# One phase for the second block's projections, head norms, rotation and recurrence

## What was changed

`latent_attention` up to its attention, and `lru` up to its norm, become one function `second_block` with one phase. The products keep their shapes. TensorE's order is: latents, x, turn of the latents, q, k and v, both gates, g, turn of q, turn of k; the g chunks move behind the gates in `K.chunks`. ScalarE alone empties all banks and computes the squares of the norms; VectorE computes the sines first, then scales the latents, convolves, normalises and rotates q and k over both tiles at once, and then does the recurrence. Attention and its norm come after the phase, then the norm of the recurrence.

```diff
-def latent_attention(K, HT, YT):
...
+def second_block(K, HT, YT):
...
+    uses = [("low", c, t) for c in range(2) for t in range(2)]
+    uses += [("x", c, o) for c in range(2) for o in range(2)]
+    uses += [("turn low", k, 0) for k in range(3)]
+    uses += [("q", t, i) for t in range(2) for i in range(2)] + [("kv", t, i) for t in range(2) for i in range(2)]
+    uses += [("recurrence", 0, o) for o in range(4)] + [("input", 0, o) for o in range(4)]
+    uses += [("g", c, o) for c in range(2) for o in range(2)]
+    uses += [("turn q", part, i) for part in range(2) for i in range(2)]
+    uses += [("turn k", part, i) for part in range(2) for i in range(2)]
+    number = {u: i for i, u in enumerate(uses)}
+    ends = [("low", 0, 1), ("low", 1, 1), ("x", 0, 1), ("x", 1, 1), ("q", 1, 1), ("kv", 1, 1),
+            ("recurrence", 0, 3), ("input", 0, 3), ("g", 0, 1), ("g", 1, 1)]
+    bank = lambda u: K.PS[:, number[u] % 8, :]
...
+    with K.phase("second block's projections and recurrence") as block:
+        @block.sync
+        def _(sp):
+            K.feed(sp, 10)
...
+            tokens(0)
+            tokens(1)
+            features("x", 0)
+            features("x", 1)
+            pe.wait_ge(lscaled.sem, lscaled.at(1))
+            for k in range(3):
+                u = ("turn low", k, 0)
+                out = start(u)
+                for t in range(2):
+                    ins = pe.transpose(out[:, t * P:t * P + P], low(t)[:, k * P:k * P + P], K.IDENT[:, :])
+                finish(ins, u)
+            w = K.take(pe)
+            for k in range(2):
+                wait_drained_use(pe, ("turn low", k, 0))
+            for t in range(2):
+                for i in range(2):
+                    u = ("q", t, i)
+                    finish(products(pe, start(u)[:, 0:384], [(LT[k][:, t * P:t * P + P], w[:, k, i * 384:i * 384 + 384])
+                                                             for k in range(2)]), u)
+            w = K.take(pe)
+            wait_drained_use(pe, ("turn low", 2, 0))
+            for t in range(2):
+                for i in range(2):
+                    u = ("kv", t, i)
+                    finish(products(pe, start(u), [(LT[2][:, t * P:t * P + P], w[:, 0, i * 512:i * 512 + 512])]), u)
+            pe.wait_ge(conv.sem, conv.at(1))
+            for kind in ("recurrence", "input"):
+                w = K.take(pe)
+                for o in range(4):
+                    u = (kind, 0, o)
+                    finish(products(pe, start(u)[:, 0:256], [(w[:, o, :], XC[:, o, :])]), u)
+            features("g", 0)
+            features("g", 1)
+            turn_heads("turn q", 0, QH)
+            turn_heads("turn k", 1, KH)
...
+            for which, HH in enumerate((QH, KH)):
+                for t in range(2):
+                    v.wait_ge(hsq.sem, hsq.at(2 * which + t + 1))
+                    ins = v.tensor_reduce(stat[:, t, :], scratch_of(t), AX.X, ALU.add)
+                    step(ins)
+                v.tensor_scalar(K.STAT[:, 0:8], K.STAT[:, 0:8], 1.0 / 192, EPS, ALU.mult, ALU.add
+                                ).then_inc(hsum.sem, hsum.up())
+                v.wait_ge(hroot.sem, hroot.at(which + 1))
+                step(v.reciprocal(K.STAT[:, 0:8], K.STAT[:, 0:8]))
+                for t in range(2):
+                    for h in range(4):
+                        ins = v.scalar_tensor_tensor(HH[:, t, h, :], HH[:, t, h, :], stat[:, t, h:h + 1],
+                                                     K.QKN[:, which, :], ALU.mult, ALU.mult)
+                step(ins)
+                a = HH[:, :, :, P:P + 64]
+                for t in range(2):
+                    v.tensor_copy(SW[:, t, :, 0:32], a[:, t, :, 32:64])
+                    ins = v.tensor_copy(SW[:, t, :, 32:64], a[:, t, :, 0:32])
+                step(ins)
+                step(v.tensor_tensor(SW, SW, trig(1), ALU.mult))
+                step(v.tensor_tensor(a, a, trig(0), ALU.mult))
+                v.tensor_tensor(a, a, SW, ALU.add).then_inc(hready.sem, hready.up())
+                v.wait_ge(hready.sem, hready.last())
...
+            for o in range(4):
+                wait_drained_use(v, ("recurrence", 0, o))
+                ins = v.tensor_scalar(A_[:, o, :], R_[:, o, :], K.SPL[:, o:o + 1], None, ALU.mult)
+            ins.then_inc(la.sem, la.up())
+            for o in range(4):
+                wait_drained_use(v, ("input", 0, o))
+            step(v.tensor_tensor(B_, I_, XC, ALU.mult))
+            v.wait_ge(ea.sem, ea.at(2))
+            step(v.tensor_scalar(M_, M_, -1.0, 1.0, ALU.mult, ALU.add))
+            v.tensor_scalar(M_, M_, 2.0 ** -100, None, ALU.max).then_inc(sa.sem, sa.up())
+            v.tensor_tensor(A_, A_, keep, ALU.mult).then_inc(own.sem, own.up())
+            v.wait_ge(sr.sem, sr.at(1))
+            step(v.tensor_tensor(M_, M_, keep, ALU.mult))
+            step(v.tensor_tensor(M_, M_, reset, ALU.add))
+            step(v.tensor_tensor(B_, B_, M_, ALU.mult))
+            for j in range(4):
+                ins = v.tensor_tensor_scan(B_[:, j, :], A_[:, j, :], B_[:, j, :], 0.0, ALU.mult, ALU.add)
+            step(ins)
+            for c in range(2):
+                for o in range(2):
+                    wait_drained_use(v, ("g", c, o))
+            step(v.tensor_tensor(GEL, G, G, ALU.mult))
+            step(v.tensor_scalar(GEL, GEL, 0.044715, 1.0, ALU.mult, ALU.add))
+            v.tensor_tensor(GEL, GEL, G, ALU.mult).then_inc(ga.sem, ga.up())
+            step(v.tensor_tensor(B_, B_, G, ALU.mult))
+            v.wait_ge(gb.sem, gb.at(1))
+            step(v.tensor_tensor(B_, B_, GEL, ALU.mult))
+            v.tensor_tensor(H_, B_, B_, ALU.mult)
...
+            def drain(u, dst, src):
+                wait_full(act, u)
+                drained_use(act.activation(dst, src, ACT.Copy), u)
+
+            for c in range(2):
+                for t in range(2):
+                    n = 256 if c == 0 else 192
+                    drain(("low", c, t), low(t)[:, 256 * c:256 * c + n], bank(("low", c, t))[:, 0:n])
+                if c == 0:
+                    act.wait_ge(soft.sem, soft.at(1))
+                    act.activation(K.SPL[:, 8:12], K.SPL[:, 8:12], ACT.Exp, scale=-1.0
+                                   ).then_inc(scal.sem, scal.up())
+                    act.wait_ge(scal.sem, scal.last())
+                    act.activation(K.SPL[:, 8:12], K.SPL[:, 8:12], ACT.Ln, bias=1.0).then_inc(softened.sem, softened.up())
+                    act.wait_ge(ranged.sem, ranged.at(1))
+                    act.activation(K.ANG[:, :, :, :], K.ANG[:, :, :, :], ACT.Sin).then_inc(sined.sem, sined.up())
+            for t in range(2):
+                for c in range(2):
+                    wait_drained_use(act, ("low", c, t))
+                for i, (a, b) in enumerate(((0, 256), (256, 384))):
+                    act.activation(scratch[:, 0:b - a], low(t)[:, a:b], ACT.Square,
+                                   accum_out=K.STAT[:, 2 * i + t:2 * i + t + 1]).then_inc(lsq.sem, lsq.up())
+                    act.wait_ge(lsq.sem, lsq.last())
+            act.wait_ge(lsum.sem, lsum.at(1))
+            act.activation(K.STAT[:, 0:4], K.STAT[:, 0:4], ACT.Sqrt).then_inc(lroot.sem, lroot.up())
+            for c in range(2):
+                for o in range(2):
+                    drain(("x", c, o), X_[:, 2 * c + o, 3:259], bank(("x", c, o))[:, 0:256])
+            for k in range(3):
+                u = ("turn low", k, 0)
+                gain = K.col("q_a", 1, k) if k < 2 else K.col("kv_a", 1)
+                wait_full(act, u)
+                drained_use(act.activation(LT[k], bank(u)[:, 0:256], ACT.Copy, scale=gain), u)
+
+            def squares(which, t, HH):
+                act.activation(scratch_of(t), HH[:, t, :, :], ACT.Square).then_inc(hsq.sem, hsq.up())
+
+            for t in range(2):
+                for i in range(2):
+                    u = ("q", t, i)
+                    drain(u, QH[:, t, 2 * i:2 * i + 2, :], bank(u)[:, 0:384].rearrange("p (h w) -> p h w", h=2))
+                for i in range(2):
+                    wait_drained_use(act, ("q", t, i))
+                squares(0, t, QH)
+            for t in range(2):
+                for i in range(2):
+                    u = ("kv", t, i)
+                    both = bank(u).rearrange("p (h s w) -> p h s w", h=2, s=2)
+                    wait_full(act, u)
+                    act.activation(KH[:, t, 2 * i:2 * i + 2, 0:P], both[:, :, 0, :], ACT.Copy
+                                   ).then_inc(scal.sem, scal.up())
+                    drained_use(act.activation(K.VB[:, t, 256 * i:256 * i + 256].rearrange("p (h w) -> p h w", h=2),
+                                               both[:, :, 1, :], ACT.Copy), u)
+            act.wait_ge(hsum.sem, hsum.at(1))
+            act.activation(K.STAT[:, 0:8], K.STAT[:, 0:8], ACT.Sqrt).then_inc(hroot.sem, hroot.up())
+            act.wait_ge(scal.sem, scal.last())
```

(195 more changed lines are left out.)

99 lines of the change are left out of this document (3 added, 96 removed).

## What the kernel has to compute

```python
h = rms_norm_2(x, norm1_g) * (1.0 + scale1) + shift1
proj = h @ w_in                                  # 1024 -> 256 | 128 | 64 | 512 | 512
q_lat, kv_lat, k_rope, x_lru, g_lru = jnp.split(proj, IN_SPLITS, axis=-1)
# latent attention, 4 heads of 128 + 64
q = (rms_norm_2(q_lat, q_a_norm) @ w_q_b).reshape(B, S, 4, 192)
kv = (rms_norm_2(kv_lat, kv_a_norm) @ w_kv_b).reshape(B, S, 4, 256)
k = concat([kv[..., :128], broadcast(k_rope)], axis=-1);  v = kv[..., 128:]
q, k = rms_norm_2(q, q_norm), rms_norm_2(k, k_norm)      # then the last 64 of each head are rotated
out = causal_softmax_attention(q, k, v)
# recurrence
xc = causal_conv4(x_lru) + conv_b
r, i = sigmoid(xc @ w_a + b_a), sigmoid(xc @ w_x + b_x)  # 4 blocks of 128
log_a = -8 * r * softplus(-lam);  a = exp(log_a);  mult = sqrt(max(1 - exp(2 * log_a), 0))
h_t = a_t * h_{t-1} + mult * i * xc                      # a = 0, mult = 1 where position is 0
lru = h * gelu(g_lru)
mixed = concat([rms_norm_2(out, attn_out_norm), rms_norm_2(lru, lru_out_norm)]);  x = x + gate1 * (mixed @ w_out)
```

## Baseline

| what | before |
|---|---|
| time, median of 3 (range) | 2560.61 us (2560.29 to 2568.04) |
| profiled execution: its time, its span | 2564.33 us, 2562.5 us |
| busy over the span: PE, DVE, ACT | 2028.3, 677.1, 426.6 us |
| first projections of the block start | 2018.39 us |
| 16 matmuls of q (384 wide), 8 of k and v (512 wide) | 7.88 us, 3.67 us |
| first `w_out` product starts | 2203.22 us |
| one DVE TENSOR_TENSOR of 128x1024 in the recurrence | 1.22 or 1.23 us |
| one ACT activation of 128x1024; one table load | 1.06 us; 1.28 us |
| `w_out` products, last weights for them issued by | 29.47 us, 2081.22 us |

### One profiled run, no edit

The page is one execution under the profiler, slowest core; times in us unless marked ns, Lnnn a source line. Parts: engine busy times, 40 slices in busy tenths (PEclk is TensorE's granted clock), DMA queues, the critical chain, the costliest instruction groups (busy, mean ns, idle before and its releaser), DMA issues. The chain is left out here.

```text
span 2562.5 us, 31660 instructions
## 1 busy us (share of the span) xinstructions
PE 2028.3 (79%) x12959; PEld 1114.0 (43%) x12959; DVE 677.1 (26%) x1812; ACT 426.6 (17%) x795; POOL 82.1 (3%) x87
## 2 busy tenths in 40 slices
PE   6969977787799999998599777777776644668885
PEld 4844654567333233323465632222222523545443
DVE  1280048842100010102346310000001244431112
ACT  2141024512010000000235100000000214111110
POOL 0000000000000000000100000000000000011111
PEclk8988988997799999999799889999998775769998
DMA  7301279932699999999310279999999110139996
GB/s 282 96 17 49 82 273 367 344 134 99 234 374 379 405 373 408 371 409 382 124 56 1 83 321 421 420 420 421 419 420 392 37 66 34 66 142 408 398 405 255
DMA packets 178348, 665.44 MB, mean 260 GB/s; under 512 B 19948, under 2 KB 63762, under 8 KB 141333
## 3 DMA queue, kind: packets, MB, share of 16 engines
q1 hardware_dynamic: 163128, 625.49, 62.8%
q0 software_dynamic: 10944, 23.09, 2.4%
q10 hardware_dynamic: 4124, 14.72, 1.4%
HBM read 653.78 MB, written 26.23 MB: 265 GB/s over the span
## 5 line engine op out<-in xcount | busy, mean ns | idle before, releaser
L2160 PE MATMUL PS<-ring,AREA 128*64 128x512 f32 x1792 | 413.6, 603 | 128.7 <-DMA ring<-moe_w_down_in 40.2
L1900 PE MATMUL PS<-ring,AREA 128*32 128x512 f32 x4608 | 508.6, 596 | 1.4 <-DMA ring<-moe_w_up_in 1.4
L132 PE MATMUL PS<-ring,AREA 128*128 128x256 f32 (+2 forms) x1496 | 333.1, 385 | 10.2 <-PEq L88 10.2
L132 PEld LDWEIGHTS PS<-ring,AREA 128*128 128x128 f32 x1496 | 286.3, 193 | 55.8 <-issue 17.2
L2160 PEld LDWEIGHTS PS<-ring,AREA 128*64 128x64 f32 x1792 | 141.8, 138 | 363.8 <-issue 350.4
L1900 PEld LDWEIGHTS PS<-ring,AREA 128*32 128x32 f32 x4608 | 144.4, 110 | 328.2 <-issue 319.8
L557 PE MATMUL PS<-IDENT,AREA 128*128 128x128 f32 (+1 forms) x286 | 54.0, 371 | 126.0 <-PEq L88 126.0
L2173 PE MATMUL PS<-ring,AREA 128*64 128x256 f32 x1024 | 122.0, 392 | 21.1 <-DMA ring<-w_gate_in 13.8
L132 PE MATMUL PS<-AREA 128*64 128x128 f32 (+5 forms) x616 | 128.9, 371 | 5.6 <-ACT AREA L823 2.8
L132 PE MATMUL PS<-AREA,ring 128*128 128x512 f32 (+1 forms) x336 | 118.9, 518 | 14.3 <-PEq L88 14.3
L557 PEld LDWEIGHTS PS<-IDENT,AREA 128*128 128x128 f32 (+1 forms) x286 | 49.3, 197 | 131.0 <-issue 130.6
(11 more groups left out here) (340 smaller groups left out, 1662.4 us busy)
## 6 DMA issues: line engine op xcount, KB each, us to landing
ring<-moe_w_gate_in SPq DMA_DIRECT2D x128, 1024.0 KB, 8.7
ring<-moe_w_up_in SPq DMA_DIRECT2D x128, 1024.0 KB, 10.2
ring<-moe_w_down_in SPq DMA_DIRECT2D x128, 1024.0 KB, 8.6
ring<-ada_w_in SPq DMA_DIRECT2D x48, 1024.0 KB, 10.4
ring<-w_gate_in SPq DMA_DIRECT2D x32, 1024.0 KB, 9.9
ring<-w_up_in SPq DMA_DIRECT2D x32, 1024.0 KB, 10.4
ring<-w_down_in SPq DMA_DIRECT2D x32, 1024.0 KB, 10.1
ring<-w_ada_in SPq DMA_DIRECT2D x24, 1024.0 KB, 7.7
```

The source lines that it names most:

```text
L132: ins = pe.matmul(out, left, right, start=first and i == 0, stop=last and i == len(pairs) - 1, skip_group_check=True)
L1900: ins = pe.matmul(K.PS[32 * j:32 * j + 32, bank, :], left[:, k, b * P + 32 * j:b * P + 32 * j + 32], w[i // 2][:, i % 2, half * 512:half * ...
L2160: ins = pe.matmul(K.PS[i * C:i * C + C, first_bank + half, :], left[:, (2 * c + k) * P + i * C:(2 * c + k) * P + i * C + C], pair[i][:, k, ...
```

## Timing with the edit

Run time went down by 2.5%.

The kernel now takes 2499.48 us (median of 4, 2490.55 to 2501.82), against 2560.45 us before (median of 4 by now, 2558.13 to 2568.04): the medians differ by 61 us. The measured ratio, 0.9747 with a 95% interval of 0.9729 to 0.9765, stands for 60 to 69 us less. The profiled executions differ by 62.5 us: span 2500.0 us after, 2562.5 us before.

What follows compares the result with a forecast made beforehand. Phases, not a single engine, were taken to bound the block's 143 us. Side by side, the work should end about 84 us after its start, so 59 us go: 2502 us forecast, range 2493 to 2515 us.

Steps and rivals of the forecast that it cites:

- No engine bounds the 143 us, the sequence of phases does: First projection to attention (104.6 us) plus recurrence (38.4 us): phases bound them, with TensorE busy 67.9 us, DMA share at most 0.31.
- TensorE can run almost without a gap: New phase up to g: projections about 28 us, latents' turn 3, q, k, v about 9, gates 3.5, g 14, ending near 58.
- The turns of q and k end near 64 us: TensorE's last work in the new phase, after gates and g end near 58 us: turns end near 64 us.
- The head norms fit under the gates and g: Norms and rotations of q and k, some 16 us of VectorE, should run while TensorE does gates and g.
- The recurrence stays exposed for 20 us: End of the phase: about 13 us of VectorE behind some 6 us of exponentials, root and table loads; TensorE idle 20 us.
- The rival, ScalarE holding the banks back: ScalarE, alone on all drains, delays each step: 59 us and 10 more lost, 2571 us; chance 0.02 of over 0.3% slower.
- Everything behind keeps its length, so 59 us go: Attention, the recurrence's norm and output products keep their length, expert weights shift forward; 143 - 84 = 59 us go.
- The clock's part: TensorE's granted clock in the new phase: near the first stretch's 0.96 instead of 0.74 and 0.59.

## Review

### Why the prediction was right

The main cause of the 61 us that the kernel lost is overlap: work of VectorE and ScalarE that TensorE used to wait for now runs beside products that do not need it. In the new kernel with only the order made serial again (sines, convolution and head norms each awaited by TensorE, the same instructions, the same single phase) the block's phase took 119.1 us instead of 80.4 us and the kernel 2536.21 us instead of 2499.48 us. That is 38.7 us of the 62.5 us by which the block's work became shorter in the profiles. Smaller parts are 17 phases fewer (8.0 us, with 17 empty phases put back into the new kernel) and cheaper head norms (6.2 us, put alone into the kernel before, two of those phases counted in both). About 10 us stay open.

- *No engine bounds the 143 us, the sequence of phases does.* Right for what follows the projections. TensorE was busy for 68.1 us of 142.9 us before, but for 41.8 us of the first 42.6. It was the order that the phases forced (38.7 us at least) much more than the barriers themselves (8.0 us for 17).
- *TensorE can run almost without a gap.* Right: in the first 60 us it waited 1.5 us for ScalarE's drains. Projections of latents and x took 27.9 us (28 forecast), products of q, k and v 8.8 us (9), gates and g about 18 us (17.5).
- *The turns of q and k end near 64 us.* Too late by 4 us, and this is the step that was mis-sized: they ended at 60.3 us. The turns of q and k were put at 6 us and took 3.9 us, and the latents' turn with its drain at 3 us and took 1.8 us. At a granted clock of 1.00, 32 transposes took 3.66 us; before, 16 of them took 3.27 us at a granted clock of 0.58 and the other 16 took 3.65 us at 0.50. The two mis-sized terms make 3.3 of the 3.6 us by which the phase (84 us forecast, 80.4 us measured) was put too long; the rest is rounding, as the terms up to g add up to 57.5 us and were taken as 58.
- *The head norms fit under the gates and g.* Right: rotated k was ready 53.4 us into the phase, g ended at 56.4 us. With gates and g put behind the head norms the phase took 97.5 us, 17.1 us more, 15.0 us of it idle time ahead of the gates.
- *The recurrence stays exposed for 20 us.* Right: 20.1 us. From the end of the last turn to VectorE's first instruction behind the root 6.7 us passed (6 forecast for exponentials, root and table loads), and from there to the last square 13.1 us (13). Two table loads of 1.28 us (exponential, root) lie on this path, the first of them almost wholly ahead of the last turn's end. The Trainium skill, "ScalarE activation tables: per-element evaluation and per-set limits", section "What a function is on this engine", puts two functions of different sets one load of 1283 ns apart; the trace agrees with 1.28 us.
- *The rival, ScalarE holding the banks back.* TensorE waited for it 1.5 us in all, and it was busy for 38.2 us of 80.4 us, though it alone drains all banks. It did hold VectorE back: 7.0 us ahead of the recurrence for the exponentials, which stood behind drains as the prediction said, and 1.7 us for the root.
- *Everything behind keeps its length, so 59 us go.* Right within the scatter: attention and its norm took 27.5 us against 28.4 us, and all of the unchanged rest 395.6 us against 401.1 us. Three variants of the new kernel with the same code there took 397.2, 398.5 and 402.1 us, so the 5.5 us are not put down to the change. The block began 5.5 us later in the new kernel's profile, and only because these two cancel do the spans differ by the block's 62.5 us. That the medians' 61 us lie so near the forecast 59 us owes something to luck, as single executions of the new kernel lie 11 us apart.

The clock's part was told as a side effect and is one: for the same products TensorE was busy 68.1 us before, 63.0 us in the serial order of the new instructions, and 58.8 us after. The granted clock averaged 0.92 over the first 27.9 us of unbroken products, was 1.00 (2.4 GHz) behind them from 2051.85 to 2084.20 us, and averaged 0.55 in the 20.1 us without any. The Trainium skill, "TensorE: Matmul & The Clock Gate", section "Part 1: The HAM clock gate (the "warmup" mystery)", says that the array is held at 1.2 GHz when idle and that activity gives it 2.4 GHz; the rows agree.

### What to carry to other kernels

Where stages with different bounding engines follow each other with a barrier after each, look for a product that does not depend on the stage in hand, and put it there: here the 14 us of g and 3.6 us of gates hid 15 us of head norms. Price such a change by laying the chain of each engine side by side, with the waits between them, and take TensorE's clock from rows like the stretch to come: here 0.92 in the first 28 us, 1.00 behind them, and 0.88 over gates, g and turns when 15 us of idle time stood ahead of them.

What ends last after the change is the next thing to move. Here that is 20 us of recurrence. Its exponentials stand in ScalarE's queue behind drains, and the attention that waits for it does not depend on it. VectorE also had work for part of its 7.0 us wait for the exponentials: g was drained by about 2081.1 us, but the first three instructions of the gelu, which need only g, now stand behind the scans (2097.10 to 2100.31 us); in the kernel before they ran while the exponentials did. Moving them back should shorten the exposed stretch by about 3 us, an estimate from these rows that no run shows.

### What the runs showed of the hardware

An empty phase, an all-engine meeting with no work in it, cost 0.47 us (17 of them 8.0 us). Four scans of 128x256 took 2.44 us in the new kernel, issued back to back, and 2.87 us in the kernel before with a wait on each for the one before it: 0.43 us for the three waits between them, 0.14 us a wait.

Code that is the same in all kernels ahead of the block brought its first product to 2018.4, 2023.9, 2011.9, 2020.7 and 2022.5 us in five profiles, a scatter of 12 us. At the gated residual of the second layer, near 1414 us, six profiles already lie 10 us apart (1408.6 to 1418.3 us). Single executions of one kernel spread as much (2490.55 to 2501.82 us for the new one). The unchanged code behind the block scatters too, 395.6 to 402.1 us in five profiles. What causes it stays open; it is why stages were compared by their own length. Two kernels are compared by medians or ratios over several executions, and a difference of a few us between two single spans says little.
